# New order of the input projections, and the bias products of an expert turn in one burst

**Profiler page.** The page is one execution under the profiler, slowest core; times in us unless marked ns, Lnnn a source line. Parts: engine busy times, 40 slices in busy tenths (PEclk is TensorE's granted clock), DMA queues, the critical chain, the costliest instruction groups (busy, mean ns, idle before and its releaser), DMA issues.

```text
span 1406.0 us, 18829 instructions
## 1 busy us (share of the span) xinstructions
PE 1352.6 (96%) x6513; PEld 884.9 (63%) x6513; DVE 1158.1 (82%) x1112; ACT 897.6 (64%) x816; POOL 260.6 (19%) x164
## 2 busy tenths in 40 slices
PE   6999995999999999999999999999999999999995
PEld 5887454666666666666666666666666666666663
DVE  5766127788888888888888888888888888888885
ACT  4133104577777777777777777777777777777774
POOL 2910001111111111111111111111111111111110
PEclk8899995999999999999999999999999999999998
DMA  8002904999999999999999999999999999999974
GB/s 268 1 1 80 371 32 167 336 374 373 374 373 374 370 374 362 384 369 378 374 371 372 370 375 379 369 372 372 372 373 374 380 375 370 377 370 375 377 291 141
DMA packets 121609, 453.03 MB, mean 322 GB/s; under 512 B 6809, under 2 KB 9666, under 8 KB 121586
## 3 DMA queue, kind: packets, MB, share of 16 engines
q1 hardware_dynamic: 111634, 424.91, 79.9%
q0 software_dynamic: 6464, 21.96, 6.5%
q10 hardware_dynamic: 3488, 5.85, 1.3%
HBM read 435.00 MB, written 17.70 MB: 322 GB/s over the span
## 4 chain that ended last, share of the span: by engine, by line
PE 94%; DMA 3%; DVE 1%; ACT 1%; issue 1%; SPq 0%; ACTq 0%; POOL 0%; POOLq 0%; DVEq 0%
PE bank L1207 52%; PE bank L1213 25%; PE bank L1133 4%; PE bank L1007 3%; PE bank L1034 3%; PE bank L1027 3%; PE bank L1193 2%; DMA ring<-in_w_in 1%; DMA wout<-in_w_out 1%; PE bank L1073 1%; PE bank L1081 0%; PE bank L1072 0%; PE bank L1082 0%; DMA sums<-y_both,to_row 0%; ACT high_of L602 0%
## 5 line engine op out<-in xcount | busy, mean ns | idle before, releaser
L824 DVE TENSOR_TENSOR ring_low<-ring,high_of 128x2048 fp32r<-128x2048 f32 x388 | 868.0, 2285 | 95.7 <-ACT high_of L602 95.7
L602 ACT ACTIVATE high_of<-ring 128x2048 fp32r<-128x2048 f32 x388 | 713.4, 1913 | 0.0
L1207 PE MATMUL bank<-high_of,x_split 128*80 128x512 f32 x2080 | 529.4, 396 | 0.0
L1207 PEld LDWEIGHTS bank<-high_of,x_split 128*80 128x80 f32 x2080 | 298.6, 148 | 165.9 <-issue 10.4
L1213 PE MATMUL bank<-ring_low,x_split 128*80 128x512 f32 x1040 | 283.3, 394 | 0.0
L494 POOL TENSOR_TENSOR pace<-steps 1x1 f32<-1x1 f32 x67 | 74.6, 1114 | 1077.3 <-ACT y_both L670 560.8
L1207 PE MATMUL bank<-high_of,act_split 128*80 128x512 f32 x1024 | 258.1, 394 | 0.0
L1213 PEld LDWEIGHTS bank<-ring_low,x_split 128*80 128x80 f32 x1040 | 153.7, 148 | 86.5 <-issue 0.2
L1207 PEld LDWEIGHTS bank<-high_of,act_split 128*80 128x80 f32 x1024 | 149.0, 148 | 79.5
L670 ACT ACTIVATE y_both<-bank,gate_c 80x512 f32<-80x512 f32 x64 | 40.3, 680 | 198.9 <-PE bank L1213 198.9
L1213 PE MATMUL bank<-ring_low,act_split 128*80 128x512 f32 x512 | 139.2, 394 | 0.0
(11 more groups left out here) (184 smaller groups left out, 781.0 us busy)
## 6 DMA issues: line engine op xcount, KB each, us to landing
ring<-in_w_gate SPq DMA_DIRECT2D x66, 2048.0 KB, 10.0
ring<-in_w_up SPq DMA_DIRECT2D x64, 2048.0 KB, 10.2
ring<-in_w_down SPq DMA_DIRECT2D x64, 2048.0 KB, 9.8
ring<-in_w_in SPq DMA_DIRECT2D x2, 2048.0 KB, 16.7
wout<-in_w_out SPq DMA_DIRECT2D x2, 2048.0 KB, 13.8
bias_use<-bias_rows SPq DMA_DIRECT2D x194, 3.0 KB
hx<-in_x SPq DMA_DIRECT2D x4, 512.0 KB, 4.2
sums<-hx ACTq DMA_DIRECT2D x1, 2048.0 KB, 8.3
```

Of the source, the lines that this page charges most:

```text
L602: s.activation(half_unit(high_of[buffer], p), half_unit(ring[ring_of[u]], p), ACT.Copy).then_inc(high_set, 1)
L824: v.tensor_tensor(half_unit(ring_low[at], p), half_unit(ring[at], p), half_unit(high_of[buffer], p), ALU.subtract).then_inc(low_set, 1)
L1207: mm(bank[first_bank + h][0:CAP, :], x[:, k0 + k, :], wh[:, k, h * COLS:(h + 1) * COLS], start=False, stop=False)
```

**Old kernel.**

| what | value |
|---|---|
| time, median of 3 runs | 1409.86 us (1409.38 to 1411.79) |
| the profiled execution | 1407.71 us, span 1406.0 us |
| TensorE busy | 1352.6 us, 96% of the span |
| VectorE busy | 1158.1 us, 82% |
| ScalarE busy | 897.6 us, 64% |
| GpSimd busy | 260.6 us, 19% |
| share of TensorE in the chain that ended last | 94% |
| data moved by DMA | 453.03 MB, mean 322 GB/s |
| the loop over experts | from about 230 to about 1375 us of the span |

**Computes.**

```python
h = concat([meta, x])                                  # (528, 1024)
u = rms_norm(h, norm_mix_g)
proj = u @ w_in + b_in                                 # queries 512, keys 128, values 128, pooling 512
a = window_attention(q, k, v, attn_sinks)              # 64-row chunks, the chunk before, and the 16 meta rows
pm = multiscale_pool(p_in, w_pool, pool_scale)         # means over 2, 4, 8, 16 rows, less the row itself
h = h + concat([a, pm]) @ w_out
f = rms_norm(h, norm_ffn_g)
logits = f @ w_router + b_router                       # top 4 of 32 experts for each row
# for each expert e, on the rows that chose it:
gate = minimum(xb @ w_gate[e] + b_gate[e], 7)
up = clip(xb @ w_up[e] + b_up[e], -7, 7)
y = ((up + 1) * gate * sigmoid(1.702 * gate)) @ w_down[e] + b_down[e]
out = rms_norm(h + weighted_sum(y), norm_final_g)      # meta rows dropped
```

**Change tried.** Projections: the values of the 512 rows follow the keys directly. The products of the meta rows, six outputs of eight products each, no longer stand ahead of them in a stretch of their own, but are put one by one between the large products of the first three query chunks; those for keys and values have moved from bank 5 to bank 7. ScalarE and VectorE take the results in a new order. Small constants and the experts' biases are loaded by SyncE behind the large weights, not by ScalarE, and each bias once, not three times.

Bias parts: GpSimd computes the three bfloat16 parts for 96 partitions by 1024 columns, where it worked on 96 by 3072 with a mask; they lie beside each other, and the rows that the loop reads are stored by 15 transfers, not 12, with up's bias of the next expert in a turn's row.

Loop: the six bias products of a turn stand together behind the second transpose of the activation: gate's (added to sums already begun), down's, and up's for the next expert. The first products of gate now begin their sums themselves.

```diff
@@ -334,6 +334,13 @@
             sp.dma_start(wkv, w_in[:, :, 512:768]).then_inc(wkv_in, 16)
             sp.dma_start(wq, w_in[:, :, 0:512]).then_inc(wq_in, 16)
             sp.dma_start(wp, w_in[:, :, 768:1280]).then_inc(wp_in, 16)
+            sp.dma_start(bv, b_in[640:768].partition_broadcast(P)).then_inc(consts_in, 16)
+            sp.dma_start(sinks[:], a["attn_sinks"][0].partition_broadcast(P)).then_inc(consts_in, 16)
+            sp.dma_start(b_router[:], a["b_router"][0].partition_broadcast(P)).then_inc(consts_in, 16)
+            sp.dma_start(w_router[:], a["w_router"][0].rearrange("(k p) n -> p k n", p=P)).then_inc(consts_in, 16)
+            sp.dma_start(w_pool, a["w_pool"][0].rearrange("g c e -> c g e")).then_inc(consts_in, 16)
+            for i, name in enumerate(("b_gate", "b_up", "b_down")):
+                sp.dma_start(bias_raw[i * NE:(i + 1) * NE, :], a[name][0]).then_inc(bias_in, 16)
             w_out = a["w_out"][0].rearrange("(k p) n -> p k n", p=P)
             start = sp.alloc_register("unit_start")
 
...
@@ -389,6 +398,8 @@
                 sp.reg_mul(bias_at, e, TURN)
                 load_bias(sp.snap(bias_at, min_val=0, max_val=(NE - 2) * TURN) + 2 * TURN, q)
 
+            for g in range(2):
+                sp.dma_start(bias_strip(g, 1, 1), bias_rows[0, 4 + g]).then_inc(up_in[1], 16)
             load_first_bias()
             sp.wait_ge(rounds_set, 1)
             rounds = sp.value_load(rounds_i[0:1, 0:1], min_val=1, max_val=ROUNDS)
@@ -468,19 +477,16 @@
                                zeros[:].unsqueeze(1).to_broadcast([CAP, 2, D // 4])).then_inc(sums_landed, 16)
 
 
-            g.tensor_scalar(minus_from[:], minus_from[:], 0.0, -1.0, ALU.is_ge, ALU.mult).then_inc(bias_step, 1)
-            pool.wait_ge(bias_in, 16 * 9)
-            g.tensor_scalar(bias_raw[:, D:2 * D], bias_raw[:, D:2 * D], 1.0, None, ALU.add).then_inc(bias_step, 1)
-            pool.wait_ge(bias_step, 2)
-            for i in range(2):
-                g.tensor_copy(bias_parts[:], bias_raw).then_inc(bias_step, 1)
-                pool.wait_ge(bias_step, 3 + 3 * i)
-                g.tensor_scalar(bias_parts[:], bias_parts[:], minus_from[:, 1 - i:2 - i], None, ALU.mult
-                                ).then_inc(bias_step, 1)
-                pool.wait_ge(bias_step, 4 + 3 * i)
-                g.tensor_tensor(bias_raw, bias_raw, bias_parts[:], ALU.add).then_inc(bias_step, 1)
-                pool.wait_ge(bias_step, 5 + 3 * i)
-            g.tensor_copy(bias_parts[:], bias_raw).then_inc(parts_set, 1)
+            pool.wait_ge(bias_in, 16 * 3)
+            g.tensor_scalar(bias_raw[NE:2 * NE, :], bias_raw[NE:2 * NE, :], 1.0, None, ALU.add).then_inc(bias_step, 1)
+            for q in range(2):
+                part = bias_parts[:, q * D:(q + 1) * D]
+                pool.wait_ge(bias_step, 1 + 2 * q)
+                g.tensor_copy(part, bias_raw).then_inc(bias_step, 1)
+                pool.wait_ge(bias_step, 2 + 2 * q)
+                g.tensor_tensor(bias_raw, bias_raw, part, ALU.subtract).then_inc(bias_step, 1)
+            pool.wait_ge(bias_step, 5)
+            g.tensor_copy(bias_parts[:, 2 * D:3 * D], bias_raw).then_inc(parts_set, 1)
 
 
             pool.wait_ge(rounds_set, 1)
@@ -538,16 +544,6 @@
                 s.activation(rstd[0:n, t:t + 1], rstd[0:n, t:t + 1], ACT.Sqrt).then_inc(rooted, 1)
 
 
-            b_in = a["b_in"][0]
-            act.dma_start(bv, b_in[640:768].partition_broadcast(P)).then_inc(consts_in, 16)
-            act.dma_start(sinks[:], a["attn_sinks"][0].partition_broadcast(P)).then_inc(consts_in, 16)
-            act.dma_start(b_router[:], a["b_router"][0].partition_broadcast(P)).then_inc(consts_in, 16)
-            act.dma_start(w_router[:], a["w_router"][0].rearrange("(k p) n -> p k n", p=P)).then_inc(consts_in, 16)
-            act.dma_start(w_pool, a["w_pool"][0].rearrange("g c e -> c g e")).then_inc(consts_in, 16)
-            for i, name in enumerate(("b_gate", "b_up", "b_down")):
-                for q in range(3):
-                    act.dma_start(bias_raw[q * NE:(q + 1) * NE, i * D:(i + 1) * D], a[name][0]).then_inc(bias_in, 16)
-
             def split_high_part(i):
                 high, whole, _ = parts_of[i]
                 for p in range(2):
@@ -562,16 +558,21 @@
             act.wait_ge(vecs_set, 1)
             act.wait_ge(proj, 1)
             s.activation(kT, bank[0][:, 0:SEQ], ACT.Identity, bias=col(VB_K, 1)).then_inc(proj_set, 1)
-            act.wait_ge(proj, 2)
-            s.activation(k_prev[:, 0, 64:PREV], bank[5][:, 0:META], ACT.Identity, bias=col(VB_K, 1))
-            for c in range(NG):
-                i = s.activation(pT[:, c, 0:META], bank[5][:, META * (1 + c):META * (2 + c)], ACT.Identity,
-                                 bias=col(VB_P + c, 1))
-            i.then_inc(proj_set, 1)
+            act.wait_ge(wp_in, 16)
             split_high_part(2)
             for c in range(4):
-                act.wait_ge(proj, 4 + c)
+                act.wait_ge(proj, 3 + c)
                 s.activation(qT[:, c, :], bank[1 + c][:], ACT.Identity, bias=col(VB_Q + c, 1)).then_inc(proj_set, 1)
+                if c == 0:
+                    act.wait_ge(meta_proj, 1)
+                    s.activation(k_prev[:, 0, 64:PREV], bank[7][:, 0:META], ACT.Identity, bias=col(VB_K, 1)
+                                 ).then_inc(meta_k_set, 1)
+                if c == 2:
+                    act.wait_ge(meta_proj, 3)
+                    for g in range(NG):
+                        i = s.activation(pT[:, g, 0:META], bank[5][:, META * g:META * (g + 1)], ACT.Identity,
+                                         bias=col(VB_P + g, 1))
+                    i.then_inc(proj_set, 1)
 
             for m in range(NT):
 
@@ -742,24 +740,28 @@
                                     ).then_inc(split_low, 1)
 
             split_low_part(0)
+            dve.wait_ge(u_T, 2 * NT + 1)
+            v.tensor_tensor(uT_meta, bank[4][:, 0:KC * META].rearrange("p (k n) -> p k n", k=KC),
+                            spread(col(VG_MIX, KC), META), ALU.mult).then_inc(u_set, 1)
             split_low_part(1)
-
 
             v.memset(k_prev[:, 0, 0:64], 0.0)
             v.memset(v_prev[0:64, 0, :], 0.0)
-            dve.wait_ge(proj_set, 2)
-            for m in range(1, NT):
-                v.tensor_copy(k_prev[:, m, 0:64], kT[:, m * P - 64:m * P])
-                v.tensor_copy(k_prev[:, m, 64:PREV], k_prev[:, 0, 64:PREV])
-            dve.wait_ge(proj, 3)
+            dve.wait_ge(proj, 2)
             dve.wait_ge(consts_in, 16 * 5)
             then(v.tensor_tensor(v_own, bank[6][:].rearrange("p (m n) -> p m n", m=NT),
                                  bv.unsqueeze(1).to_broadcast([P, NT, P]), ALU.add))
+            dve.wait_ge(proj_set, 1)
+            for m in range(1, NT):
+                v.tensor_copy(k_prev[:, m, 0:64], kT[:, m * P - 64:m * P])
+                v.tensor_copy(v_prev[0:64, m, :], v_own[64:128, m - 1, :])
+            dve.wait_ge(meta_k_set, 1)
             for m in range(NT):
-                v.tensor_tensor(v_prev[64:PREV, m, :], bank[5][0:META, 128:256], bv[0:META, :], ALU.add)
                 if m:
-                    i = v.tensor_copy(v_prev[0:64, m, :], v_own[64:128, m - 1, :])
+                    v.tensor_copy(k_prev[:, m, 64:PREV], k_prev[:, 0, 64:PREV])
+                i = v.tensor_tensor(v_prev[64:PREV, m, :], bank[7][0:META, 128:256], bv[0:META, :], ALU.add)
             i.then_inc(v_set, 1)
+            dve.wait_ge(meta_proj, 3)
             split_low_part(2)
 
             def pool_windows(g):
@@ -1042,20 +1044,44 @@
             for k in range(KC):
                 i = tr(bank[4][:, k * META:(k + 1) * META], meta_n[:, k * P:(k + 1) * P])
             i.then_inc(u_T, 1)
-            pe.wait_ge(u_set, 2 * NT + 1)
-            pe.wait_ge(wp_in, 16)
-            project(bank[5][:, 0:META], lambda k: wkv[:, k, 0:128], lambda k: uT_meta[:, k, :])
-            for c in range(NG):
-                project(bank[5][:, META * (1 + c):META * (2 + c)], lambda k: wp[:, k, c * P:(c + 1) * P],
-                        lambda k: uT_meta[:, k, :])
-            project(bank[5][0:META, 128:256], lambda k: uT_meta[:, k, :], lambda k: wkv[:, k, 128:256]).then_inc(proj, 1)
             for m in range(NT):
                 i = project(bank[6][:, m * P:(m + 1) * P], lambda k: uT[:, k, m * P:(m + 1) * P],
                             lambda k: wkv[:, k, 128:256])
             i.then_inc(proj, 1)
+
+            def meta_k(k):
+                return mm(bank[7][:, 0:META], wkv[:, k, 0:128], uT_meta[:, k, :], start=k == 0, stop=k == KC - 1)
+
+            def meta_v(k):
+                return mm(bank[7][0:META, 128:256], uT_meta[:, k, :], wkv[:, k, 128:256], start=k == 0,
+                          stop=k == KC - 1)
+
+            def meta_p(g, k):
+                return mm(bank[5][:, META * g:META * (g + 1)], wp[:, k, g * P:(g + 1) * P], uT_meta[:, k, :],
```

(74 more changed lines are left out.)

**After the run.** About level: a run takes 0.27% less time than it did.

The changed kernel takes 1406.22 us (median of 9 runs, 1402.14 to 1406.96) where the kernel before takes 1409.72 us (median of 9, 1407.55 to 1411.79). The ratio is 0.9973, 95% interval 0.9963 to 0.9982: faster by 0.27%, not by the 1.2% that was forecast. The profiled execution has a span of 1404.4 us.

What follows compares the result with a forecast made beforehand. TensorE was taken to set the pace in both the projections and the expert loop. From 1409.9 us, 9 for the projections and 7.5 for the loop were subtracted, giving 1393.4; the forecast was 1393.5 us, range 1386 to 1402.

Steps and rivals of the forecast that it cites:

- 9 us from the projections: Projections: values first and small products between large ones end the query products near 65 us instead of 73.9.
- 7.5 us from the loop: Expert loop: about 0.23 us saved in each of 32 turns, 7 to 8 us in all, entered as 7.5.
- six biases in one burst save 0.23 us a turn: Expert loop: six bias products take about 0.55 us; one stream restart (0.07 us) and part of 0.09 us waits go.
- no wait of TensorE: Expert loop: TensorE sets the pace and waits for nothing that the trace shows.
- the scores begin 9 us earlier: Ahead of the scores: the query products end near 65 us instead of 73.9, 9 us won.
- the small products took 13.3 us in all, not 11: Query products: small instructions at 0.113 to 0.116 us each add 11 us to the large ones' 22.0 us.
- ScalarE starts to round the query operands to high parts near 18 us: Projections: ScalarE's split starts near 18 instead of 25.7 us, as its DMA issues are gone.
- the high and low halves are ready when the values end: Projections: the split halves are ready when the 512 rows' values end, near 32 us.
- VectorE's copies are no longer held up: Projections: GpSimd's shorter bias work stops delaying VectorE's copies, which keeps the gain from being lost behind them.
- nothing behind the queries takes back what they won: Behind the projections: the 9 us won at the query products is subtracted in full from the kernel's time.
- the DMA engines, at a share of 1.01, would not take the gain back: Expert loop: tiles land 10 us after issue in a 35.5 us turn; DMA shouldn't take the gain back, perhaps some.
- The strongest way to end slower: Query products: mixed stream granted half clock, large products' 22.0 us doubles, kernel near 1415 us; slower overall had chance 0.04.

**Why the prediction was wrong.**

The forecast was 1393.5 us: 9 us from the projections, 7.5 us from the loop. Measured were 1406.2 us, 3.5 us less than before. A turn of the loop is the work for one expert; four turns make one body of the loop's program, and each body begins with a table load of ScalarE.

**The main cause: the loop gives back what it saves, behind a table load.** Step: six biases in one burst save 0.23 us a turn, and TensorE, which waits for nothing in the loop, hands that on in full. The size was nearly right: turns of 35.53 us became 35.33 us. The handing on failed. In the first turn of each body of four, ScalarE loads its table (1.28 us) and runs a small activation (0.20 us) before the high parts of up. VectorE, which follows it, ended the activation 0.25 us before TensorE wanted it; after the change TensorE comes 1.0 us sooner and waits (0.72 us idle at six of the seven places, 0.92 us at the first), and that turn takes 36.17 us. Loop before 1130.1 us, after 1130.2 us. With the load moved ahead of the loop the changed kernel takes 1398.8 us (ratio 0.9923, 0.9903 to 0.9943), all its turns are 35.3 us and its loop is 5.9 us shorter (the rest of that time lies ahead of the loop, where that profiled execution was granted more clock); the same move in the kernel before changes nothing (0.9993, 0.9983 to 1.0004). With only the six biases put in one burst, and the projections as they were, the ratio is 0.9991 (0.9981 to 1.0001); with the changed projections and the biases back in their old places it is 0.9964 (0.9950 to 0.9977). The prediction read from "no wait of TensorE" that the other engines had slack; a wait of zero says only that the room wasn't negative. The room was 1.05 us in three turns of four and 0.25 us in the fourth; after the change none is left: the activation ends 0.05 to 0.06 us ahead of its use in all of them.

**Projections, ahead of the scores: right in kind, too large.** Step: the scores begin 9 us earlier. They begin 5.3 us earlier. Two terms were mis-sized. The keys' products before the values ran partly at half clock in the profiled execution (granted clock 0.61 from 16 to 20 us, where the kernel before has 1.00): their end came 1.7 us later; in the kernel with the table load moved, which has the same code there, it did not occur, so it comes in some executions and not in others: three of the five traces of kernels with the changed projections have it, and none of the three without. And the small products took 13.3 us in all, not 11: those for the meta keys and pooling cost 0.113 us an instruction between the large ones, as forecast, but the 16 for the meta values 0.26 us each (0.75 us from large to large with two of them, 0.23 us without), where all were priced alike. It is the place between large products that makes these dear: with the 96 small instructions in one stretch ahead of the queries the same 16 took 0.12 us each, but there the clock fell to half.

**What went as said ahead of the scores.** Steps: ScalarE starts to round the query operands to high parts near 18 us, the high and low halves are ready when the values end, and VectorE's copies are no longer held up. It starts at 16.9 us, the low halves end at 30.9 us and the values at 33.3 us; VectorE's copies took up to 7.8 us each while GpSimd was at its bias parts and take at most 2.0 us now. One reading was wrong, that TensorE is busy without a break from the first projections on: in the kernel before it waits 1.3 us for weights behind the keys, 4.9 us for those of the output projection, and 3.3 and 6.9 us ahead of the loop.

**Behind the projections: a loss that was not foreseen.** Step: nothing behind the queries takes back what they won. From the first scores to the first output product the changed kernel takes 70.9 us where it took 68.2 us. TensorE is granted half the clock for 6.8 us, from 71.5 us on, while it does the small score products and the first pooling products; the kernel before has the full clock there. So of 5.3 us 2.3 reach the loop. The stretch is there in each of the five traces with the changed projections, loads and bias parts, also with TensorE's old order put back, so it does not need the new order; it is in none of the three without them. Which of the parts brings it stays open.

**The transfers.** Step: the DMA engines, at a share of 1.01, would not take the gain back. That was right: the kernel with the table load moved ahead of the loop moves the same weights in a loop of 1124.3 us, at a share of 1.02 and 375 GB/s.

**The strongest way to end slower**, half the clock in the mixed stream of small and large products, did not come: the granted clock is 1.00 from 24 to 70 us.

The parts add up: 9 - 3.7 - 2.8 = 2.5 us ahead of the loop (2.3 in the trace), and 0 from the loop in place of 7.5. The spans of the two profiled executions differ by 1.6 us; the 0.7 us lost behind the last gathered expert's places were not followed. The medians differ by 3.5 us; the profiled execution of the kernel before is 2.0 us below its median, and a trace shows one execution.

**What to carry to other kernels.**

Before time is taken from the engine that sets the pace, measure on each of its waits how long before its use the other engine's result is ready, and do so for every kind of turn, not for one: here one turn in four had 0.25 us and the others 1.05 us where the change took 1.0 us. In the turns where TensorE waits, the burst moved behind the wait was paid in full, and of the 1.0 us taken away ahead of it only 0.1 us was gained (21.03 us from the first product behind the down products to the transposes, where it was 21.15 us).

A one-time cost at the head of an unrolled loop body (a table load, a small activation) is paid once a body. It can be free for as long as the pacing engine hides it, as it was in the kernel before, and it should be moved out of the loop before the pacing engine's work is cut.

**What the hardware showed that was not expected.**

- A share of 1.01 of the DMA engines at 373 GB/s was no limit: the loop became 5.9 us shorter with the same transfers.
- TensorE was granted half the clock for 6.8 us with no idle time longer than 0.8 us in the 45 us before it, in each of five traces with the changed projections, loads and bias parts, and not in three without them, with the same instructions of TensorE from the last query products on.
- The same kernel's executions differ in the clock granted: with the biases back in their old places, 1401.9 to 1403.9 us at a mean of 0.980 to 0.982 and 1407.1 to 1407.9 us at 0.977 to 0.979.
- Small float32 products with 128x16 weights and 128 columns took 0.12 us an instruction in a stretch of their own and 0.26 us between products of 512 columns; those with 128x128 weights and 16 columns took 0.11 us in both places, at full clock.
- Six bias products of 3 rows by 512 columns in strips of their own, the last two in strips already used, take 0.56 us from start to next start; four in four strips 0.35 us, and two in two strips 0.34 us.
- ScalarE's table was loaded once for the whole loop when a use of it stood right ahead of the loop: one table load of 1283 ns there and none in the loop, where there had been eight.
